# Shared keys: blocks made in the value stage, their split moved to the head of the compression stage, two tiles split ahead

**Profiler page.** How to read it: one execution, slowest core, us unless ns; L and a number is a source line. 1 busy time by engine, 2 the same in 40 slices (tenths; PEclk the granted TensorE clock), 3 DMA queues, 4 the chain that set the end, 5 groups by cost and what they waited for, 6 DMA issues and landing times. The chain is left out here.

```text
span 3493.5 us, 64341 instructions
## 1 busy us (share of the span) xinstructions
PE 3258.6 (93%) x20806; PEld 2906.5 (83%) x20806; DVE 2235.8 (64%) x4469; ACT 1791.7 (51%) x3670; POOL 1166.7 (33%) x1216
## 2 busy tenths in 40 slices
PE   7997899998899999998999999997889889999997
PEld 7987898997599876997789999986579868899997
DVE  8965687788677552688545555554558784555555
ACT  5556545447544453557544444454555564444443
POOL 2233021225012004286643333310306786233332
PEclk9999999999999999999999999998899999999999
DMA  5540587883177453450455555554044315555554
GB/s 179 181 145 19 188 327 268 302 324 120 67 290 283 162 181 122 143 181 19 136 167 187 184 186 186 183 168 140 7 148 161 107 50 187 173 187 185 184 186 152
DMA packets 163283, 590.84 MB, mean 169 GB/s; under 512 B 18628, under 2 KB 19268, under 8 KB 162888
## 3 DMA queue, kind: packets, MB, share of 16 engines
q1 hardware_dynamic: 143984, 521.95, 44.8%
q10 hardware_dynamic: 19160, 67.18, 5.1%
HBM read 588.00 MB, written 1.06 MB: 169 GB/s over the span
## 5 line engine op out<-in xcount | busy, mean ns | idle before, releaser
L319 PEld LDWEIGHTS ps<-hT,parts 128*128 128x128 f32 x12864 | 1596.3, 193 | 82.5 <-DVE parts L143 37.7
L319 PE MATMUL ps<-hT,parts 128*128 128x256 f32 x12864 | 1613.5, 285 | 50.0 <-DVE parts L143 27.9
L143 DVE TENSOR_TENSOR parts<-ring,parts 128x512 fp32r<-128x512 f32 x1752 | 1166.7, 701 | 554.5 <-ACT parts L138 545.1
L138 ACT ACTIVATE parts<-ring 128x512 fp32r<-128x512 f32 x1930 | 1156.2, 628 | 573.1 <-PE ps L319 542.6
L319 PE MATMUL ps<-parts,gatedT 128*128 128x512 f32 x4128 | 1010.2, 397 | 7.6 <-DVE parts L143 7.6
L319 PEld LDWEIGHTS ps<-parts,gatedT 128*128 128x128 f32 x4128 | 764.2, 190 | 175.0 <-POOL gatedT L1057 7.9
L1193 POOL TENSOR_TENSOR gatedT<-acted,iota 128x256 fp32r<-128x256 f32 x264 | 165.3, 626 | 1410.1 <-PE ps L319 1197.5
L1164 ACT ACTIVATE acted<-ps 128x256 f32<-128x256 f32 x264 | 101.9, 386 | 586.3 <-PE ps L319 586.2
L143 POOL TENSOR_TENSOR parts<-ring,parts 128x512 fp32r<-128x512 f32 x178 | 227.7, 1302 | 373.0 <-ACT parts L138 371.8
L1196 POOL TENSOR_TENSOR gatedT<-acted,gatedT 128x256 fp32r<-128x256 f32 x264 | 313.6, 1188 | 20.7
L1177 DVE TENSOR_TENSOR acted<-acted,big 128x256 f32<-128x256 f32 x176 | 75.0, 426 | 359.4 <-ACT acted L1164 359.4
(11 more groups left out here) (341 smaller groups left out, 2132.4 us busy)
## 6 DMA issues: line engine op xcount, KB each, us to landing
ring<-wts SPq DMA_DIRECT2D x965, 512.0 KB, 3.4
big<-mod_wts ACTq DMA_DIRECT2D x112, 512.0 KB, 5.0
big<-rows SPq DMA_DIRECT2D x15, 512.0 KB, 5.3
big<-mod_bias ACTq DMA_DIRECT2D x14, 512.0 KB, 4.3
big<-mod_rows SPq DMA_DIRECT2D x4, 512.0 KB, 4.9
big<-peer_keys SPq DMA_DIRECT2D x2, 1024.0 KB, 5.0
x<-x_in SPq DMA_DIRECT2D x1, 1024.0 KB, 5.3
big<-s_bc ACTq DMA_DIRECT2D x4, 256.0 KB, 3.3
```

The costliest lines, as they stand in the source:

```text
L138: act.activation(self.part(n, half, 0), self.raw(n, half), ACT.Copy).then_inc(self.hi_done, 1)
L143: v.tensor_tensor(self.part(n, half, 1), self.raw(n, half), self.part(n, half, 0).bitcast(F32), ALU.subtract).then_inc(self.lo_done, 1)
L319: last = pe.matmul(out, a(x), b(y), start=start and x + y == 0, stop=stop and x == 1)
```

**Timings so far.**

- median of 3 runs: 3494.46 us (3494.37 to 3495.84)
- the profiled execution's own time: 3495.26 us
- span of its trace: 3493.5 us
- mean granted TensorE clock: 0.973
- TensorE matmuls, busy: 3258.6 us, 93%
- TensorE weight loads, busy: 2906.5 us, 83%
- VectorE, busy: 2235.8 us, 64%
- ScalarE, busy: 1791.7 us, 51%
- GpSimd, busy: 1166.7 us, 33%

**Computes.**

```python
def nsa_shared_kv(xs, w_kv, cmp_pe, cmp_w1, cmp_b1, cmp_w2):
    B, S, _ = xs.shape                       # 1, 256
    G, hd = NSA_GROUPS, NSA_HEAD_DIM         # 4, 64
    kv = (xs @ w_kv).reshape(B, S, N_BRANCH, 2, G, hd).transpose(2, 3, 0, 4, 1, 5)
    pieces = kv[0].reshape(2, B, G, S // CMP_STRIDE, CMP_STRIDE, hd)
    blocks = jnp.concatenate([pieces[:, :, :, :-1], pieces[:, :, :, 1:]], axis=4)
    blocks = blocks + cmp_pe[:, None, None, None]
    n_cmp = blocks.shape[3]                  # 15
    flat = blocks.reshape(2, B, G, n_cmp, CMP_LEN * hd)
    hid = jax.nn.gelu(jnp.einsum('cbgnf,cfh->cbgnh', flat, cmp_w1) + cmp_b1[:, None, None, None])
    comp = jnp.einsum('cbgnh,chd->cbgnd', hid, cmp_w2)
    ...
```

**Patch.** The key stage (16 tiles) now splits the first value tile before it ends, and the value stage the first compression tile. With `ahead=1`, both also end with the activation of one column that loads the table of the square root. The 32 additions that make the blocks go from a stage of their own to the end of VectorE's program in the value stage. The stage `split_columns` is gone: the split of the blocks into `hT`, in one half for the keys and one for the values, stands at the head of the compression stage, where TensorE waits for the low part of the half that it uses (`blocks_lo`). The split of compression tiles begins after those already split, and the clearing of the gelu's spread buffer comes after the splits on VectorE and no longer before them.

```diff
@@ -2402,7 +2402,7 @@
             act.activation(kvs[0:64, f, :], ps[0:64, 0:T], ACT.Copy)
             return act.activation(kvs[64:128, f, 0:T - 1], ps[64:128, 1:T], ACT.Copy)
         return act.activation(k.kT[:, f - 8, :], ps, ACT.Copy)
-    project_columns(k, 16, keep, entry=ModEntry(k, N_KV, more=(N_NSA, other_columns(k))))
+    project_columns(k, 16, keep, entry=ModEntry(k, N_KV, more=(N_NSA, other_columns(k))), ahead=1)
 
 
     first = k.w.take(4)
@@ -2426,10 +2426,8 @@
                 k.w.wait_used(act, first + 3)
                 for tt in range(TT):
                     act.activation(k.val[:, tt, :], k.ps[:, tt, :], ACT.Copy)
-        splitting(k, block, first, 4, after)
-
-
-    with stage(k, "blocked") as (s, block):
+        splitting(k, block, first, 4, after, ahead=1)
+
         @block.vector
         def _(v):
             for c in range(2):
@@ -2438,12 +2436,13 @@
                     v.tensor_scalar(blk[:, c, m, :].rearrange("p (g n) -> p g n", g=NG),
                                     kvs[:, 4 * c:4 * c + 4, 2 * m:2 * m + CS * (NCMP - 1) + 1:CS],
                                     col(k, "cmp_pe", 16 * c + m), None, ALU.add).then_inc(s["blocked"], 1)
-    split_columns(k, blk.rearrange("p c m n -> p (c m) n"), 32)
 
     first = k.w.take(8)
+    done = k.w.split_before(first)
     k.w.split_to = first + 9
+    blocks = lambda lo, c: part(k, lo, 32, NB)[:, 16 * c:16 * c + 16, :]
     NB = NG * NCMP
-    with stage(k, "w2_in rows turned gelued spread zeroed multiplied") as (s, block):
+    with stage(k, "blocks_hi blocks_lo w2_in rows turned gelued spread zeroed multiplied") as (s, block):
         @block.sync
         def _(sp):
             sp.dma_start(w2k, k.dram["cmp_w2k"]).then_inc(s["w2_in"], 16)
@@ -2453,6 +2452,7 @@
         @block.tensor
         def _(pe):
             for c in range(2):
+                pe.wait_ge(s["blocks_lo"], c + 1)
                 for q in range(4):
                     for half in range(2):
                         n = first + 4 * c + q
@@ -2481,7 +2481,9 @@
 
         @block.scalar
         def _(act):
-            for f in range(8):
+            for c in range(2):
+                act.activation(blocks(0, c), blk[:, c], ACT.Copy).then_inc(s["blocks_hi"], 1)
+            for f in range(done, 8):
                 k.w.split_hi(act, first + f)
             for c in range(2):
                 k.w.wait_used(act, first + 4 * c + 3)
@@ -2500,9 +2502,12 @@
 
         @block.vector
         def _(v):
+            for c in range(2):
+                v.wait_ge(s["blocks_hi"], c + 1)
+                v.tensor_tensor(blocks(1, c), blk[:, c], blocks(0, c).bitcast(F32), ALU.subtract).then_inc(s["blocks_lo"], 1)
+            for f in range(done, 9):
+                k.w.split_lo(v, first + f)
             v.memset(big[:, 4608:5632], 0.0).then_inc(s["zeroed"], 1)
-            for f in range(9):
-                k.w.split_lo(v, first + f)
             v.wait_ge(s["zeroed"], 1)
             v.wait_ge(s["gelued"], 4)
             for h in range(2):
```

**Forecast.** The prediction took TensorE to bound the kernel, idle only in two gaps at stage borders. A start 8.0 us sooner at the compression product plus 0.8 us for late tiles sum to 8.8 us: 3485.7 us, range 3483.6 to 3488.6.

**After the run.** The kernel needs nearly the same time, 0.29% less.

| | before | after |
|---|---|---|
| median, us (8 runs each) | 3494.92 (3494.30 to 3499.74) | 3485.36 (3483.45 to 3488.21) |
| ratio, 95% interval | | 0.9971 (0.9962 to 0.9979) |
| the profiled execution, us | 3495.26 | 3488.21 |
| span of its trace, us | 3493.5 | 3486.2 |
| mean granted clock | 0.973 | 0.975 |

The account below looks back on a forecast made before the run.

Parts of the forecast that it names:

- TensorE's gaps are on the path: TensorE's idle 2.70 us ahead of the value product and 14.60 us ahead of the compression product delay the whole kernel.
- The value product starts 1.1 us sooner: At the key stage's end, first halves need no split after the border; TensorE starts at 2366.9 instead of 2367.95.
- The compression product starts 8.0 us sooner: Early split, blocks, border and half the block split lead to a TensorE start at 2385.7 instead of 2393.72.
- An earlier transfer of the fifth compression tile gives another 0.8 us: In the compression product, that transfer starts beside the block split; ScalarE's waits of 1.11 and 0.61 us shrink, worth 0.8 us.
- The clock moves the end by a microsecond or so either way: Granted clock is 0.50 around the compression product's start again; when it rises shifts the end by about a microsecond.
- The rival, that a shorter gap pays by keeping the clock up: Set up for the experiments: most of the gain is TensorE's granted clock, kept up by a shorter gap; no chance given.
- The ring of weight tiles falls behind and makes it slower, 3502 us: After denser splits the ring lags and the clock stays low through both products behind: 3502 us; slower given 0.03.

**Why the prediction was right, and which term of it was mis-sized.**

The forecast was a gain of 8.8 us to 3485.7 us, all of it from gaps of TensorE at two stage borders. The measured median is 3485.36 us against 3494.92 (ratio 0.9971, interval 0.9962 to 0.9979). The traces give 8.55 us by the start of the query product, the first of the next stage, and 8.83 us at the end of the span.

The main cause: the change took work and stage borders out of a gap in which TensorE had nothing to do. The gap ahead of the compression product went from 14.60 to 7.44 us, and that ahead of the value product from 2.70 to 1.34 us; the compression product started 8.55 us sooner, counted in both traces from the start of the key stage's first product, which lies ahead of the change. Put in one after the other, the parts of the change made it start sooner by:

- 3.03 us for the two tiles split ahead (1.34 us at the value product, 1.68 us at the compression product). About 0.4 of the 1.68 us are, by an estimate from the rows of before, the clearing of a buffer that stood ahead of the first weight tile's low part on VectorE and moved behind the splits;
- 3.64 us more for the blocks made in the value stage. Their 5.8 us of VectorE and one border no longer follow the product; instead the value stage lasts as long as the blocks do, 4.4 us beyond its product;
- 1.88 us more for the split of the blocks at the head of the compression stage, where TensorE waits for its first half only and a border is gone.

Point by point:

- *TensorE's gaps are on the path.* Right. The 8.55 us were still there at the query product and 8.83 us at the end of the span, while the busy times hardly moved (TensorE 3258.6 us before, 3259.6 after; VectorE 2235.8 and 2235.1).
- *The value product starts 1.1 us sooner.* It was 1.37 us. The whole first tile was split by then, so TensorE started at the border itself, where the forecast had kept a little of the wait.
- *The compression product starts 8.0 us sooner.* It was 8.55 us. The forecast followed the right chain: the early split waits for the value product's sixth half tile, the blocks wait for that split on VectorE, then border and half a block split. The small differences were 0.3 us at the value product and a border of 0.76 us (blocks end at 2383.69, ScalarE starts at 2384.45) where about 1 us was taken. The forecast's own terms also add up to a start near 2385.5, not the 2385.7 that it gives: about 0.2 us are rounding.
- *An earlier transfer of the fifth compression tile gives another 0.8 us.* This step missed. From its start to the first transpose behind it the compression product took 14.02 us, against 13.72 before: 0.3 us were lost, not 0.8 gained. The wait of ScalarE for late tiles did shrink by 0.74 us, from 1.11 + 0.61 to 0.98 us; but that was the wait of a helper and not of TensorE. The granted clock stayed at 0.50 for the first 4.8 us of the product, against 3.1 us before, and TensorE set much of the pace there. With TensorE kept busy through the gap in both kernels, the clock at 1.00, the product took 12.86 us in the old kernel and 12.62 in the new one. So what the new kernel has ready earlier, tiles and their splits, is worth about 0.24 us to the product, and the half clock cost it 0.86 us before and 1.40 after, which is 0.54 us against the change. These are differences of single traces. Whether the longer time at the half clock belongs to the change is not shown: in the kernels with the early splits alone and with the blocks moved too, gaps of 12.92 and 9.25 us were followed by 2.8 and 3.1 us at 0.50. The query product, the same code in all six kernels and begun at 0.50 in each, stayed there for 3.0 to 6.2 us.
- *The clock moves the end by a microsecond or so either way.* It was within that: holding it up in the gap gave 0.39 us at the query product in the old kernel and 0.92 us in the new one. The Trainium skill ("TensorE: Matmul & The Clock Gate", "What's actually happening") says that "the default state is throttled, and activity releases the throttle." The traces agree: the clock fell to 0.50 in the idle gap (to 0.67 on average from 2379 to 2386) and stayed at 1.00 where matmuls of no use filled it.
- *The rival, that a shorter gap pays by keeping the clock up.* It doesn't hold. The old kernel with TensorE kept busy through the gap, clock 1.00, took 3496.72 us against 3496.35 (ratio 1.0002, 0.9993 to 1.0012), and in the changed kernel the clock fell to 0.50 in the shorter gap all the same.
- *The ring of weight tiles falls behind and makes it slower, 3502 us.* It didn't: ScalarE's waits for tiles went from 1.72 to 0.98 us.

That the total came out at 8.55 to 8.83 us, so near 8.8, is partly luck: a start 0.55 us better than forecast and a product 1.1 us worse than forecast; another 0.3 us came back between the transposes and the query product, where the clock was higher for the first small product (0.66 us instead of 1.11). The 0.28 us by the end of the span are within what traces differ by there: behind the start of the query product, the same code took between 1075.26 and 1077.64 us in the six traces.

**What to carry to other kernels.**

Where an engine stands still at a border, list what runs in the gap and ask of each piece what it really reads: the blocks read only what the key stage had written and could run under the value product; their split overwrites that product's operand and could not. Moved work isn't free of its new neighbours: the early split made the blocks wait for the product's sixth half tile, so 5.8 us of work and a border bought 3.64 us. Whether the blocks do better ahead of that split was not run. When a product moves right behind a shorter gap, price it at the half clock too, with some room, and not by the waits that its helpers show.

**What the runs showed of the hardware.**

A gap half as long didn't shorten the time at the half clock behind it: after 14.60 us of idle time the clock rose 3.1 us into the product, after 12.92 us 2.8 us into it, after 9.25 us 3.1 us and after 7.44 us 4.8 us into it, in one trace each. The idle time does not put these in order. In the query product, the same code in all six kernels, the rise came 3.0 to 6.2 us after its start, so a difference of 2 us between two traces need not come from the kernel. Two windows show it, of before (the product began at 2417.96) and of the kernel with the early splits and the blocks moved (2412.42):

```profile
2420.00:2424.00 4.00, 4.00 (x21) 4.00 (x20) 2.26 (x5) 1.08 (x4) 0.00 (x0) 0.50 0.31 99
```

```profile
2416.00:2420.00 4.00, 4.00 (x35) 4.00 (x35) 2.01 (x4) 1.67 (x4) 0.00 (x0) 1.00 0.41 133
```

Filling the gap with matmuls kept the clock at 1.00, yet in the changed kernel it fell sooner afterwards, at about 2401.2 of that trace in the pause at the transposes, 2.4 us behind the first of them. Without the filling it fell 4.5 us behind the first transpose. Of the 1.40 us won in the product 0.33 were lost there before the next stage.
